# Square sum 0 one tile later, and VectorE's branch remainder and normalise ahead of the takes of the first fill tiles

## The chip, the cores and the metric

The program runs on one core of a Trainium2 chip. The metric is device microseconds of one execution. The kernel before takes 2154.16 us, the median of 3 runs (2152.61 to 2155.45). Five engines run their own instruction streams and meet at semaphores: TensorE (PE, matmuls), VectorE (DVE), ScalarE (ACT), GpSimd (POOL) and SyncE (SP, which here issues the large DMA copies).

## The reference, cut to what matters

The program is two blocks of two layers each on 256 tokens of width 1024, in fp32. The first block has a layer with a gated delta rule and a layer with sparse attention (three branches: compressed, selected, window), each followed by a mixture of experts. The second block has, twice, a SwiGLU network, a mixer with three attention branches, and another SwiGLU network. The change touches the first mixer of block one, the attention of its second, and both mixers of block two:

```
# gated delta layer: the norm of q and k is a sum of squares over each head
q = l2_normalize(qkv[..., :hk]) * (GDN_HEAD_DIM ** -0.5)
g = -jnp.exp(a_log) * jax.nn.softplus(a + dt_bias)
# sparse layer, for each block of 128 queries
o = gt[..., 0:1] * o_cmp + gt[..., 1:2] * o_sel + gt[..., 2:3] * o_win
# mixer of block two, twice
oa = window_sink_attention(...); ob = neighbourhood_attention(...); oc = dense_block_attention(...)
up = jnp.einsum('blnc,ncd->blnd', branches, w_branch)
g = jax.nn.sigmoid(gates.reshape(B, L, N_BRANCH, D_MODEL))
return jnp.sum(g * up, axis=2) @ w_out
```

## The kernel before, in words

Every matmul of a dense layer is computed in fp32 as three products of split operands: weights_high by source_high, weights_high by source_low and weights_low by source_high (L359, L360, L361). A *tile* is 128 outputs of such a layer: 24 matmuls for a contraction of 1024, 12 for one of 512 (the branch products of the mixer). A *panel* is 128 x 2048 fp32 weights, 1 MB, which holds two of the long tiles or four of the short ones. SP streams panels into a ring of three (load_panel, L445); the next load into a slot starts once VectorE has made the remainder of the panel in it. ScalarE rounds a panel to its high part (TileStream.high, L2280), VectorE subtracts that to get the low part (TileStream.low, L2294). Tiles write into three PSUM banks in turn.

What PE waits for at the start of a tile (TileStream.multiply and open):

```
        elif c == 0 and half != 1:
            pe.wait_ge(pr.split_lo.sem, self.split_lo + p + 1)
```

The first tile of a panel (c == 0) waits for that panel's low part. Every tile t also waits until tile t-3 has been taken out of its bank, by ScalarE (evict) or by VectorE (take). Both of these functions, called for the first tile of a panel, begin with making the *next* panel's high or low part. The low part of panel p+1 is therefore made in VectorE's stream at the place where the first tile of panel p is taken.

The gated delta layer (gdn_layer, L2298 on) runs 32 tiles; behind some tiles PE sums squares (square_sum, L2498, one matmul with a matrix of ones), by default the square of tile t-5 behind tile t, and for some tiles the list in summed_behind. The first square sum also waits for VectorE's rows() (L2818), since it writes into a bank that rows() reads.

The attention of the sparse layer (nsa_layer, L3007 on) and the two mixers (hybrid_mixer) work in units, one per group of heads, block of queries and branch: 20 units in the sparse layer, 18 in the first mixer (6 for each branch), 12 in the second (4 for each branch). While a unit's softmax is in work, PE computes dense tiles in between. One turn u of the mixer's loop is, on PE: scores of unit u+2, the tiles of fill[0], weigh(u-1), the transposes of unit u in two parts with the tiles of fill[1] between and fill[2] behind them. On ScalarE: scores out, exponentials of unit u+1, evictions of fill[0], out_high(u-1) (L3927, L3924), then the rest. On VectorE: max_of(u+2), take(fill[0]), out_low(u-1) (L4091), normalise(u+1) (L4072 to L4081), a mask, take(fill[1]) and take(fill[2]). out_low(u-1) waits for out_high(u-1) on ScalarE, that waits for weigh(u-1) on PE, and weigh(u-1) stands in PE's stream behind the tiles of fill[0]. Which tiles stand in which fill is a table written out by hand (FILL for the first mixer, GRID_FILL for the second, NSA_FILL for the sparse layer, with one list of tiles per unit). In the sparse layer the same loop has one fill per unit, and the functions are at L3389 to L3403 (max_of), L3411 to L3418 (normalise) and L3426 (out_low).

Of the kernel before, what the change touches and what calls it, by code (L numbers as in the profile page):

```python
# [2333 lines left out]
def gdn_layer(pr, block, hand):  # L2334
# [12 lines left out]
    with ExitStack() as ctx:  # L2347
# [97 lines left out]
        def _(pe):  # L2445
# [76 lines left out]
                        mm = pe.transpose(bank(K_BANKS[h // 4])[:, h % 4, :], k[:, h, chunk[0]], ident)  # L2522
                mm.then_inc(pe_n.sem, 1)

            summed_behind = {12: [], 13: [7], 14: [8, 9], 15: [10, 11], 16: [12], 17: []}
            pe.wait_ge(pr.ones_set.sem, pr.ones_set.at(2))
            for _ in range(10):
                pe.matmul(ps[:, 2, 0:P], pr.full_ones, pr.full_ones, start=True, stop=True)
# [478 lines left out]
def nsa_layer(pr, block, hand):  # L3007
# [8 lines left out]
    n_units = len(units)  # L3016
    outs = [sum(x.last for x in units[:n]) for n in range(n_units + 1)]
    S_B, T_B, O_B = 3, 5, 7
    with ExitStack() as ctx:
# [339 lines left out]
        def _(dve):  # L3359
# [19 lines left out]
            def max_of(u):  # L3379
                x = units[u]  # L3380
                n, s, row = rows(x, u)
                dve.wait_ge(sm.sem, sm.at(u + 1))
                if u >= 3:
                    dve.wait_ge(tn.sem, tn.at(u - 2))
                if x.pooled:
                    src = ps[:, S_B, 0:P].rearrange("p (h c) -> p h c", h=8)[:, :, 0:x.keys]
                    first = 2 * CMP_BLOCK // 2 - 1 + (0 if x.t else P)
                    near = bias[:, 8 * x.group:8 * x.group + 8, first:first + CMP_STRIDE * (x.keys - 1) + 1:CMP_STRIDE]
                    ins = dve.tensor_tensor(s, src, near, ALU.add)  # L3389
                else:  # L3390
                    src = ps[:, S_B:S_B + 2, :].rearrange("p b (a c) -> p a b c", a=2)[:, :, :, 0:x.keys]
                    for j in range(4):
                        ins = dve.tensor_tensor_reduce(s[:, j, :], src[:, j // 2, j % 2, :], bias[:, 4 * x.group + j, (1 - x.t) * P:SEQ], 1.0, LOWEST,
                                                       ALU.add, ALU.max, row(0)[:, j:j + 1])
                ins.then_inc(sd.sem, 1)
                dve.wait_ge(sd.sem, sd.at(u + 1))
                if x.pooled:
                    ins = dve.tensor_reduce(row(0), s, AX_X, ALU.max, negate=True)
                else:
                    ins = dve.tensor_scalar(row(0), row(0), -1.0, None, ALU.mult)  # L3400
                if x.pooled:
                    do(ins)
                    ins = dve.tensor_tensor(s, s, row(0).unsqueeze(2).to_broadcast([P, n, x.keys]), ALU.add)  # L3403
                ins.then_inc(mx.sem, 1)

            def normalise(u):
                x = units[u]
                n, s, row = rows(x, u)
                dve.wait_ge(ex.sem, ex.at(u + 1))
                if x.pooled:  # L3410
                    do(dve.tensor_reduce(row(1), s, AX_X, ALU.add))  # L3411
                    coef, dst = gate_cmp[:, x.t, 8 * x.group:8 * x.group + 8], probs_cmp[:, 2 * x.group + x.t, :, 0:x.keys]
                else:
                    coef = gate[:, x.t, :].rearrange("p (h b) -> p h b", b=3)[:, 4 * x.group:4 * x.group + 4, x.branch + 1]
                    dst = s
                do(dve.reciprocal(row(2), row(1)))
                do(dve.tensor_tensor(row(2), row(2), coef, ALU.mult))
                dve.tensor_tensor(dst, s, row(2).unsqueeze(2).to_broadcast([P, n, x.keys]), ALU.mult).then_inc(pb.sem, 1)  # L3418

            def out_low(u):  # L3420
                x = units[u]
                if not x.last:
                    return
                dve.wait_ge(po.sem, po.at(outs[u + 1]))
                at, cols = slice(2 * x.group, 2 * x.group + 2), slice(x.t * P, x.t * P + P)
                dve.tensor_tensor(o_lo[:, at, cols], ps[:, O_B, 0:2 * P].rearrange("p (a q) -> p a q", a=2),  # L3426
                                  o_hi[:, at, cols].bitcast(F32), ALU.subtract).then_inc(ol.sem, 1)
# [15 lines left out]
            for u in range(n_units):  # L3443
                if u + 2 < n_units:
                    max_of(u + 2)
                for t in NSA_FILL.get(u, []):
                    take(t)
                if u == n_units // 2:
                    lin.low(dve, 11)
                if u:  # L3450
                    out_low(u - 1)
                if u + 1 < n_units:
                    normalise(u + 1)
            dve.wait_ge(pr.split_hi.sem, lin.split_hi + 13)
            hand.mixer_low(dve, lin.first + 12, hand.more_hi[:, :], hand.more_lo[:, :], pr.split_lo.sem)
            out_low(n_units - 1)
# [49 lines left out]
def hybrid_mixer(pr, block, relay, layer, norm_gain, next_gain):  # L3506
# [6 lines left out]
    per, toks, unit_fill = (4, GRID, GRID_FILL) if final else (6, ALL, FILL)  # L3513
    n_units = 3 * per
# [5 lines left out]
    with ExitStack() as ctx:  # L3520
# [466 lines left out]
        def _(dve):  # L3987
# [78 lines left out]
            def normalise(u):  # L4066
                x = units[u]
                n = 1 if x.meta else 4
                dve.wait_ge(ex.sem, ex.at(u + 1))
                row = lambda m: st[:, u % 3, m, 0:n]  # L4070
                if x.branch == 1:
                    do(dve.tensor_tensor(row(1), row(1), row(3), ALU.add))  # L4072
                do(dve.reciprocal(row(2), row(1)))
                s = scores[:, u % 3, 0:n, 0:x.keys]
                if not x.meta:
                    dve.tensor_tensor(probs_meta[:, u % 2, :, 0:META], s[:, :, 0:META],
                                      row(2).unsqueeze(2).to_broadcast([P, 4, META]), ALU.mult)
                    s = s[:, :, META:L]
                    dve.tensor_tensor(s, s, row(2).unsqueeze(2).to_broadcast([P, 4, SEQ]), ALU.mult).then_inc(pb.sem, 1)
                    return  # L4080
                dve.tensor_tensor(s, s, row(2).unsqueeze(2).to_broadcast([P, n, x.keys]), ALU.mult).then_inc(pb.sem, 1)  # L4081
# [68 lines left out]
            for u in range(n_units):  # L4150
                if u + 2 < n_units:
                    max_of(u + 2)
                for t in unit_fill[u][0]:
                    take(t)
                if u:
                    out_low(u - 1)
                if u + 1 < n_units:
                    normalise(u + 1)
                if u in MASKED:
                    if u == MASKED[0]:  # L4160
                        dve.wait_ge(pr.bias_in.sem, pr.bias_in.at(16 * 32))
                        dve.wait_ge(pr.masks_in.sem, pr.masks_in.at(16))
                    t, half = divmod(MASKED.index(u), 2)
                    some = bias[:, t, 4 * half:4 * half + 4, :]
                    near = pr.const("mask_b")[:, t * SEQ:(t + 1) * SEQ].unsqueeze(1).to_broadcast([P, 4, SEQ])
                    do(dve.tensor_tensor(some, some, near, ALU.add))
                for t in unit_fill[u][1] + unit_fill[u][2]:
                    take(t)
# [100 lines left out]
```

## Time and profile before

| | |
|---|---|
| median of 3 runs | 2154.16 us |
| the profiled execution | 2153.0 us |
| its span | 2151.2 us |
| PE busy | 2111.8 us, 98% |
| DVE busy | 1625.2 us, 76% |
| ACT busy | 1208.1 us, 56% |
| mean granted clock of PE | 0.998 |

PE is busy nearly everywhere; the clock column of the page shows 9 (90% or more of full speed) in every slice. The units of the two mixers lie in the stretches 1090 to 1290 us and 1740 to 1960 us. The span is shorter than the execution's time by 1.8 us, which lie around it.

### The profile page before, as it was taken

To read this page: it belongs to the slowest core of one execution; us is meant where nothing else is said; L and a number is where in the kernel's file an instruction comes from. 1 tells how busy PE (TensorE), PEld (TensorE's weight loads), DVE (VectorE), ACT (ScalarE), POOL (GpSimd) and SP (SyncE) were. 2 spreads that over 40 slices of the span, in tenths; PEclk is the share of its full clock that TensorE was granted. 3 is DMA by queue.
4 is the path that set the end of the run, shared out by engine and by line. 5 is a ranking of instruction groups with operands and counts; after the bars stand their busy time and mean duration, and the time that the engine had idled before them with its cause. 6 is when DMAs were issued, how large, how long until landed. Compare 5 with 4: busy or idle time off the path is not lost.

```text
span 2151.2 us, 39111 instructions
## 1 busy us (share of the span) xinstructions
PE 2111.8 (98%) x15789; PEld 1944.1 (90%) x15789; DVE 1625.2 (76%) x2368; ACT 1208.1 (56%) x1748; POOL 167.7 (8%) x184
## 2 busy tenths in 40 slices
PE   9999999999999999999999999999999999999998
PEld 8988888798788879999988999999999998998887
DVE  6875888856788888777866668777877877668775
ACT  5855777656777766333565544334333466546444
POOL 2131000002000000000600000001000410001000
PEclk9999999999999999999999999999999999999999
DMA  8622699884269984555833346553655663446562
GB/s 234 188 73 78 223 345 328 298 231 148 78 218 344 331 291 150 177 174 177 214 99 118 118 157 216 176 174 122 213 172 176 166 189 101 133 160 206 187 200 82
DMA packets 258954, 401.45 MB, mean 187 GB/s; under 512 B 17209, under 2 KB 204466, under 8 KB 258802
## 3 DMA queue, kind: packets, MB, share of 16 engines
q1 hardware_dynamic: 253522, 385.09, 53.7%
q0 software_dynamic: 5168, 14.17, 2.7%
q8 instruction: 109, 1.79, 0.3%
q14 instruction: 43, 0.35, 0.0%
q10 hardware_dynamic: 112, 0.05, 0.0%
HBM read 390.02 MB, written 7.86 MB: 185 GB/s over the span
## 4 chain that ended last, share of the span: by engine, by line
PE 84%; DVE 8%; ACT 5%; issue 2%; DMA 1%; SPq 0%; DVEq 0%; ACTq 0%
PE psum_banks L359 16%; PE psum_banks L361 16%; PE psum_banks L360 16%; PE psum_banks L368 6%; PE psum_banks L370 6%; PE psum_banks L369 6%; PE psum_banks L377 3%; PE psum_banks L378 2%; DVE weights_low L798 1%; PE psum_banks L3697 1%; DVE weights_low L2294 1%; PE psum_banks L2451 1%; PE psum_banks L1562 1%; PE psum_banks L352 1%; PE psum_banks L2550 1%
## 5 line engine op out<-in xcount | busy, mean ns | idle before, releaser
L359 PE MATMUL psum_banks<-source_high_low,weights_high 128*128 128x272 f32 (+1 forms) x1824 | 529.7, 290 | 1.0 <-DVE source_high_low L645 0.8
L361 PE MATMUL psum_banks<-source_high_low,weights_low 128*128 128x272 f32 (+1 forms) x1824 | 523.3, 287 | 0.0
L360 PE MATMUL psum_banks<-source_high_low,weights_high 128*128 128x272 f32 (+1 forms) x1824 | 523.2, 287 | 0.0
L798 DVE TENSOR_TENSOR weights_low<-weight_ring,weights_high 128x2048 fp32r<-128x2048 f32 x131 | 293.6, 2293 | 81.9 <-ACT weights_high L792 81.8
L359 PEld LDWEIGHTS psum_banks<-source_high_low,weights_high 128*128 128x128 f32 x1824 | 343.5, 188 | 3.8 <-DVE source_high_low L645 1.4
L360 PEld LDWEIGHTS psum_banks<-source_high_low,weights_high 128*128 128x128 f32 x1824 | 344.9, 189 | 0.4
L361 PEld LDWEIGHTS psum_banks<-source_high_low,weights_low 128*128 128x128 f32 x1824 | 343.2, 188 | 0.0
L792 ACT ACTIVATE weights_high<-weight_ring 128x2048 fp32r<-128x2048 f32 x131 | 242.0, 1908 | 165.3 <-PE psum_banks L361 137.8
L2294 DVE TENSOR_TENSOR weights_low<-weight_ring,weights_high 128x2048 fp32r<-128x2048 f32 x92 | 213.7, 2323 | 127.3 <-ACT weights_high L2280 126.8
L2280 ACT ACTIVATE weights_high<-weight_ring 128x2048 fp32r<-128x2048 f32 x91 | 173.7, 1908 | 16.3 <-PE psum_banks L361 16.2
L809 ACT ACTIVATE silu_gate<-silu_gate 128x272 f32<-128x272 f32 (+1 forms) x88 | 37.7, 428 | 252.4 <-DVE silu_gate L829 205.1
L361 PE MATMUL psum_banks<-hidden_high,weights_low 128*128 128x272 f32 x528 | 153.2, 290 | 0.0
L359 PE MATMUL psum_banks<-hidden_high,weights_high 128*128 128x272 f32 x528 | 152.2, 288 | 0.5 <-DVE h L843 0.5
L360 PE MATMUL psum_banks<-hidden_low,weights_high 128*128 128x272 f32 x528 | 152.2, 288 | 0.0
L1898 DVE TENSOR_TENSOR weights_low<-weight_ring,weights_high 128x2048 fp32r<-128x2048 f32 x52 | 119.1, 2291 | 19.0 <-ACT weights_high L1675 18.5
L843 DVE SCALAR_TENSOR_TENSOR h<-psum_banks,h 128x272 f32<-128x272 f32 x264 | 107.7, 436 | 33.5 <-PE psum_banks L361 30.2
L377 PE MATMUL psum_banks<-source_high_low,weights_high 128*128 128x512 f32 x352 | 123.8, 395 | 0.7 <-DVE hidden L822 0.7
L633 POOL TENSOR_TENSOR normed<-normed 128x272 f32<-128x272 f32 (+1 forms) x35 | 36.0, 1027 | 953.6 <-ACT normed L625 951.0
L1675 ACT ACTIVATE weights_high<-weight_ring 128x2048 fp32r<-128x2048 f32 x52 | 99.3, 1913 | 13.1 <-PE psum_banks L370 13.1
L359 PEld LDWEIGHTS psum_banks<-hidden_high,weights_high 128*128 128x128 f32 x528 | 99.4, 188 | 0.9 <-DVE h L843 0.9
L361 PEld LDWEIGHTS psum_banks<-hidden_high,weights_low 128*128 128x128 f32 x528 | 99.5, 188 | 0.0
L360 PEld LDWEIGHTS psum_banks<-hidden_low,weights_high 128*128 128x128 f32 x528 | 99.3, 188 | 0.0
(594 smaller groups left out, 5086.5 us busy)
## 6 DMA issues: line engine op xcount, KB each, us to landing
weight_ring<-ffn_w_in SPq DMA_DIRECT2D x88, 1024.0 KB, 6.9
weight_ring<-w_in SPq DMA_DIRECT2D x48, 1024.0 KB, 5.4
weight_ring<-ffn_w_out SPq DMA_DIRECT2D x44, 1024.0 KB, 5.0
weight_ring<-moe_w_down SPq DMA_DIRECT2D x24, 1024.0 KB, 7.0
weight_ring<-moe_w_gate SPq DMA_DIRECT2D x44, 512.0 KB, 4.7
weight_ring<-moe_w_up SPq DMA_DIRECT2D x44, 512.0 KB, 6.4
weight_ring<-gdn_w_in SPq DMA_DIRECT2D x16, 1024.0 KB, 6.3
more_ring<-moe_w_gate SPq DMA_DIRECT2D x32, 512.0 KB, 4.7
```

The lines of the kernel that those rows point to most:

```text
L359: pe.matmul(out, w_hi, x_hi, start=start, stop=False)
L360: pe.matmul(out, w_hi, x_lo, start=False, stop=False)
L361: return pe.matmul(out, w_lo, x_hi, start=False, stop=stop)
L368: pe.matmul(out, x_hi, w_hi, start=start, stop=False)
L369: pe.matmul(out, x_hi, w_lo, start=False, stop=False)
L370: return pe.matmul(out, x_lo, w_hi, start=False, stop=stop)
L377: pe.matmul(bank.rearrange("p (s c) -> p s c", s=2), w_hi, x_both, start=start, stop=False)
L792: act.activation(split_at(par, part)[0], pr.ring[:, n % RING, :], ACT.Copy).then_inc(hi_n.sem, 1)
L798: dve.tensor_tensor(lo, pr.ring[:, n % RING, :], hi.bitcast(F32), ALU.subtract).then_inc(lo_n.sem, 1)
L1898: dve.tensor_tensor(lo, ring_at(u, part), hi.bitcast(F32), ALU.subtract).then_inc(lo_n.sem, 1)
L2280: act.activation(self.halves(p)[0], self.pr.ring[:, n % RING, :], ACT.Copy).then_inc(self.pr.split_hi.sem, 1)
L2294: dve.tensor_tensor(lo, self.pr.ring[:, n % RING, :], hi.bitcast(F32), ALU.subtract).then_inc(self.pr.split_lo.sem, 1)
```

## The change

Three edits, all of them of order. In the gated delta layer square sum 0 moves from behind tile 5 to behind tile 6, where sum 1 stands. In VectorE's loop over the units of the sparse layer, out_low(u-1) and normalise(u+1) move ahead of the takes of the unit's fill tiles, and in unit 10 ahead of the low part of panel 11. In VectorE's loop over the units of the mixers (one code for both), out_low(u-1) and normalise(u+1) move ahead of the takes of fill[0], and with that ahead of the low part that the first tile of a panel among them makes.

```
-            summed_behind = {12: [], 13: [7], 14: [8, 9], 15: [10, 11], 16: [12], 17: []}
+            summed_behind = {5: [], 6: [0, 1], 12: [], 13: [7], 14: [8, 9], 15: [10, 11], 16: [12], 17: []}
...
             for u in range(n_units):
                 if u + 2 < n_units:
                     max_of(u + 2)
+                if u:
+                    out_low(u - 1)
+                if u + 1 < n_units:
+                    normalise(u + 1)
                 for t in NSA_FILL.get(u, []):
                     take(t)
                 if u == n_units // 2:
                     lin.low(dve, 11)
-                if u:
-                    out_low(u - 1)
-                if u + 1 < n_units:
-                    normalise(u + 1)
...
             for u in range(n_units):
                 if u + 2 < n_units:
                     max_of(u + 2)
-                for t in unit_fill[u][0]:
-                    take(t)
                 if u:
                     out_low(u - 1)
                 if u + 1 < n_units:
                     normalise(u + 1)
+                for t in unit_fill[u][0]:
+                    take(t)
                 if u in MASKED:
```

The streams of ACT, POOL and SP are the same. On PE only the square sum moves. In the gated delta layer PE's stream around the first square sum was this; L2498 is the sum, L359 to L361 are a dense tile's products:

```order
L361 MATMUL psum_banks<-slots,weights_low 128x256
L359 MATMUL psum_banks<-slots,weights_high 128x256
L360 MATMUL psum_banks<-slots,weights_high 128x256
L361 MATMUL psum_banks<-slots,weights_low 128x256
L2498 MATMUL psum_banks<-squares,full_ones 128x256
L359 MATMUL psum_banks<-slots,weights_high 128x256
L360 MATMUL psum_banks<-slots,weights_high 128x256
L361 MATMUL psum_banks<-slots,weights_low 128x256
```

And 24 matmuls further on it is now:

```order
L361 MATMUL psum_banks<-slots,weights_low 128x256
L359 MATMUL psum_banks<-slots,weights_high 128x256
L360 MATMUL psum_banks<-slots,weights_high 128x256
L361 MATMUL psum_banks<-slots,weights_low 128x256
L2498 MATMUL psum_banks<-squares,full_ones 128x256 x2
L359 MATMUL psum_banks<-slots,weights_high 128x256
L360 MATMUL psum_banks<-slots,weights_high 128x256
L361 MATMUL psum_banks<-slots,weights_low 128x256
```

Sum 0 has passed one tile and stands beside sum 1.

In VectorE's stream of the first mixer, unit 8 (L2294 is the low part that the first fill tile makes, L4012 takes a tile, L4091 is out_low, L4072 to L4079 are normalise, L4063 ends the maximum of unit 10 and L4047 begins that of unit 11), before:

```order
L4063 TENSOR_TENSOR softmax_stats<-sinks,softmax_stats 128x1
L2294 TENSOR_TENSOR weights_low<-weight_ring,weights_high 128x2048
L4012 SCALAR_TENSOR_TENSOR normed<-gates,psum_banks 128x272 x2
L4091 TENSOR_TENSOR branch_low<-psum_banks,branch_high 128x2x128
L4072 TENSOR_TENSOR softmax_stats<-softmax_stats 128x4
L4073 RECIPROCAL softmax_stats<-softmax_stats 128x4
L4076 TENSOR_TENSOR meta_probs<-scores,softmax_stats 128x4x16
L4079 TENSOR_TENSOR scores<-scores,softmax_stats 128x4x256
L4012 SCALAR_TENSOR_TENSOR normed<-gates,psum_banks 128x272 x2
L4047 TENSOR_TENSOR scores<-psum_banks,consts_mask 128x272
```

and now:

```order
L4063 TENSOR_TENSOR softmax_stats<-sinks,softmax_stats 128x1
L4091 TENSOR_TENSOR branch_low<-psum_banks,branch_high 128x2x128
L4072 TENSOR_TENSOR softmax_stats<-softmax_stats 128x4
L4073 RECIPROCAL softmax_stats<-softmax_stats 128x4
L4076 TENSOR_TENSOR meta_probs<-scores,softmax_stats 128x4x16
L4079 TENSOR_TENSOR scores<-scores,softmax_stats 128x4x256
L2294 TENSOR_TENSOR weights_low<-weight_ring,weights_high 128x2048
L4012 SCALAR_TENSOR_TENSOR normed<-gates,psum_banks 128x272 x4
L4047 TENSOR_TENSOR scores<-psum_banks,consts_mask 128x272
```

The low part and the first two takes have moved behind out_low and normalise.

In VectorE's stream of the second mixer, unit 8, as a difference (the same names):

```order
 L4058 TENSOR_REDUCE softmax_stats<-scores 128x4
-L2294 TENSOR_TENSOR weights_low<-weight_ring,weights_high 128x2048
-L4091 TENSOR_TENSOR branch_low<-psum_banks,branch_high 128x2x128
-L4073 RECIPROCAL softmax_stats<-softmax_stats 128x4
-L4076 TENSOR_TENSOR meta_probs<-scores,softmax_stats 128x4x16
-L4079 TENSOR_TENSOR scores<-scores,softmax_stats 128x4x256
-L2294 TENSOR_TENSOR weights_low<-weight_ring,weights_high 128x2048
+L4091 TENSOR_TENSOR branch_low<-psum_banks,branch_high 128x2x128
+L4073 RECIPROCAL softmax_stats<-softmax_stats 128x4
+L4076 TENSOR_TENSOR meta_probs<-scores,softmax_stats 128x4x16
+L4079 TENSOR_TENSOR scores<-scores,softmax_stats 128x4x256
+L2294 TENSOR_TENSOR weights_low<-weight_ring,weights_high 128x2048 x2
```

Two low parts that stood around out_low and normalise now follow each other behind them.

## Rows read from the trace of the kernel before

**Rows 1.** The page: busy time and share; copies, KB each, us to landing.
```profile
PE 2111.8 (98%) x15789; PEld 1944.1 (90%) x15789; DVE 1625.2 (76%) x2368; ACT 1208.1 (56%) x1748; POOL 167.7 (8%) x184
...
weight_ring<-gdn_w_in SPq DMA_DIRECT2D x16, 1024.0 KB, 6.3
```
**Rows 2.** PE's waits, whole span: line, released by, total us, times, longest.
```profile
PE psum_banks L2498 <- DVE decay_small L2818: 2.5, 1, 2.5
PE psum_banks L3184 <- DVE scores L3418: 2.4, 2, 1.5
...
PE psum_banks L3180 <- DVE cmp_probs L3418: 1.6, 1, 1.6
...
PE psum_banks L359 <- DVE gates L4012: 0.3, 1, 0.3
```
**Rows 3.** Busy us by window, with PE's granted clock (PEclk).
```profile
core 0: us, PE busy (x) PEld busy (x) DVE busy (x) ACT busy (x) POOL busy (x), PEclk, DMA share, GB/s
...
42.00:44.00 2.00, 2.00 (x11) 2.00 (x11) 1.65 (x1) 0.00 (x0) 0.00 (x0) 0.50 0.98 201
...
554.00:556.00 2.00, 2.00 (x10) 1.17 (x7) 1.37 (x6) 0.28 (x1) 0.00 (x0) 0.50 0.98 323
...
524.00:526.00 2.00, 2.00 (x20) 1.71 (x19) 1.90 (x7) 1.59 (x4) 0.00 (x0) 1.00 1.02 361
```
**Rows 4.** PE's timeline, delta layer: start, us, engine, line, operation [idle before].
```profile
40.49 0.47 PE L359 MATMUL psum_banks<-slots,weights_high 128*128 128x256 f32 x1
...
45.28 0.47 PE L359 MATMUL psum_banks<-slots,weights_high 128*128 128x256 f32 x1
...
48.59 0.47 PE L359 MATMUL psum_banks<-slots,weights_high 128*128 128x256 f32 x1
```
**Rows 5.** DMA in 43 to 44 us: copies issued there, us to landing.
```profile
weight_ring<-gdn_w_in SPq DMA_DIRECT2D x1, 1024.0 KB, 21.4
```
**Rows 6.** DMA in 40 to 66 us: queue, packets, MB, share of the engines.
```profile
q0 software_dynamic: 937, 3.46, 64.2%
```
**Rows 7.** ACT's timeline in the delta layer.
```profile
65.13 1.93 ACT L2280 ACTIVATE weights_high<-weight_ring 128x2048 fp32r<-128x2048 f32 x1
```
**Rows 8.** PE's timeline in the delta layer, square sum 7.
```profile
69.65 0.70 PE L2498 MATMUL psum_banks<-squares,full_ones 128*128 128x256 f32 x2 [0.80 <-ACT squares L2642]
```
**Rows 9.** DVE's timeline in the sparse layer, unit 10.
```profile
549.62 2.29 DVE L2294 TENSOR_TENSOR weights_low<-weight_ring,weights_high 128x2048 fp32r<-128x2048 f32 x1 [1.03 <-ACT weights_high L2280]
...
552.97 0.35 DVE L3389 TENSOR_TENSOR scores<-psum_banks,toeplitz_bias 128x120 f32<-128x120 f32 x1
```
**Rows 10.** DVE's timeline in the first mixer, unit 8.
```profile
1163.72 2.29 DVE L2294 TENSOR_TENSOR weights_low<-weight_ring,weights_high 128x2048 fp32r<-128x2048 f32 x1 [2.43 <-ACT weights_high L2280]
1165.93 0.78 DVE L4012 SCALAR_TENSOR_TENSOR normed<-gates,psum_banks 128x272 f32<-128x272 f32 x2
1166.63 0.42 DVE L4091 TENSOR_TENSOR branch_low<-psum_banks,branch_high 128x256 fp32r<-128x256 f32 x1
...
1168.63 0.78 DVE L4012 SCALAR_TENSOR_TENSOR normed<-gates,psum_banks 128x272 f32<-128x272 f32 x2
```
**Rows 11.** ACT's timeline there: out_high of unit 7's output.
```profile
1164.65 0.38 ACT L3927 ACTIVATE branch_high<-psum_banks 128x256 fp32r<-128x256 f32 x1 [0.96 <-PE psum_banks L3768]
```
**Rows 12.** PE's timeline there: the first matmul of tile 40.
```profile
1167.00 0.37 PE L359 MATMUL psum_banks<-branch_high,weights_high 128*128 128x272 f32 x1
```
**Rows 13.** DVE's timeline in the second mixer, unit 8.
```profile
1854.16 2.29 DVE L2294 TENSOR_TENSOR weights_low<-weight_ring,weights_high 128x2048 fp32r<-128x2048 f32 x1 [1.53 <-ACT weights_high L2280]
1857.73 0.42 DVE L4091 TENSOR_TENSOR branch_low<-psum_banks,branch_high 128x256 fp32r<-128x256 f32 x1 [1.28 <-ACT branch_high L3927]
...
1858.42 1.22 DVE L4079 TENSOR_TENSOR scores<-scores,softmax_stats 128x1024 f32<-128x1024 f32 x1
```
**Rows 14.** PE's timeline there: weigh(7), and the first matmul of tile 47.
```profile
1856.67 0.60 PE L3768 MATMUL psum_banks<-probs_turned,values 128*64 128x256 f32 x4
...
1857.61 0.36 PE L359 MATMUL psum_banks<-source_high_low,weights_high 128*128 128x256 f32 x1
```
**Rows 15.** Line L2294 in the second mixer: duration min/median/max, first and last start.
```profile
L2294 DVE TENSOR_TENSOR weights_low<-weight_ring,weights_high x26: 2284/2293/2295, 1742.2 to 1952.8; 128x2048 fp32r<-128x2048 f32 x26
```

More of the change, by code:

```diff
@@ L2523, in prepare @@
                 mm.then_inc(pe_n.sem, 1)
-            summed_behind = {12: [], 13: [7], 14: [8, 9], 15: [10, 11], 16: [12], 17: []}
+            summed_behind = {5: [], 6: [0, 1], 12: [], 13: [7], 14: [8, 9], 15: [10, 11], 16: [12], 17: []}
             pe.wait_ge(pr.ones_set.sem, pr.ones_set.at(2))
@@ L3445, in _ @@
                     max_of(u + 2)
+                if u:
+                    out_low(u - 1)
+                if u + 1 < n_units:
+                    normalise(u + 1)
                 for t in NSA_FILL.get(u, []):
@@ L3449, in _ @@
                     lin.low(dve, 11)
[L3450 to L3453, printed above, removed]
             dve.wait_ge(pr.split_hi.sem, lin.split_hi + 13)
@@ L4152, in _ @@
                     max_of(u + 2)
-                for t in unit_fill[u][0]:
-                    take(t)
                 if u:
@@ L4158, in _ @@
                     normalise(u + 1)
+                for t in unit_fill[u][0]:
+                    take(t)
                 if u in MASKED:
```

## The prediction

> **What bounds the kernel now.** I read the page first: PE is busy for 2111.8 us, 98% of the span, VectorE for 76% [rows 1]. So a change can win only where PE waits or runs at its lower clock, and can lose wherever VectorE becomes late for PE. Then the list of PE's waits: the three places that the change aims at are the 2.5 us ahead of square sum 0, 2.4 us in two waits ahead of the transposes of the sparse layer and 1.6 us ahead of one of a compressed unit [rows 2]. In the mixers the largest wait of PE is the 0.3 us for a take of gates [rows 2], so there is nearly nothing to win there. Third, the granted clock by windows: it fell to 0.50 (1.2 GHz of 2.4) right behind the wait of 2.5 us and behind that of 1.6 us, and stayed at 1.00 behind the one of 1.5 us [rows 2, 3]. The price of one such fall: the tile that begins at 40.49 is followed by its next at 45.28, 4.79 us, and that one by its next at 48.59, 3.31 us [rows 4]; 1.48 us. Last I took the timelines of PE, ScalarE and VectorE side by side in each unit, and moved the instructions.
>
> **Square sum 0.** Gone are 2.5 us of wait and the fall of the clock behind it, 1.5 us: PE gets to tile 7 about 4.0 us earlier. The cost of the sum itself moves along. What is late next is panel 7. Its copy takes 21.4 us where the median copy of this layer takes 6.3 [rows 1, 5]; while it is under way a store that POOL issued holds 64.2% of the engines' time [rows 6]. The copy is issued behind VectorE's low part of panel 4, which the edit does not touch, so it lands when it did, and ScalarE's high part of that panel begins at 65.13, without a break behind other work [rows 7]. Behind this, in ScalarE's order, stands the square for which PE waits at 69.65 [rows 8]. PE, 4.0 us early, then waits 4.0 us longer there: 0.8 becomes about 5, and a clock fall behind it costs up to 1.5. Ends: -4.0 if the landing gives way, +1.5 if all of it stays and the clock falls for a full tile; I take +1.0, near the second, since the row of the copy is by far the nearest. The Trainium skill (DMA: Bandwidth & Descriptors, Queues, rings and completion order) says that each DMA engine takes turns between the queues that have work, a packet at a time. The trace agrees with it in the 21.4 us of a copy beside the store's 64.2%; by it the copy's landing does not depend on PE.
>
> **Sparse layer.** In unit 3 normalise no longer stands behind a low part of 2.29 us: the wait of 1.5 us goes, and the second of 0.9 us (2.4 less 1.5) becomes shorter or stays. In unit 10 the low part of panel 11 (549.62, 2.29 us) now starts behind out_low and normalise, and with it what follows it, the scores of unit 13 at 552.97 [rows 9]: the wait of 1.6 us at the transpose goes and one of about 2.2 at the next scores comes; the clock falls as before. In unit 6 the low part now waits for out_low, and the maxima come about 0.6 us later. Sum: -1.5 + 0.6 + 0.5, -0.4; ends -5.5 (2.4 + 1.6 + 1.5, all waits and the fall gone) and +1.5 (all replaced, one fall more).
>
> **Mixers: what becomes late.** Where fill[0] holds the first tile of a panel, its take begins with the next panel's low part. In the order before, that low part ran while PE was still in the tiles of fill[0]: VectorE waited for ScalarE's high part and began it at once. Now it stands behind out_low(u-1), and that needs ScalarE's out_high, which needs PE's weigh(u-1), which stands behind all tiles of fill[0]. Two units in full, one of each layer.
>
> First mixer, unit 8, with fills [37, 38], [39], [40]: the low part began at 1163.72 and the takes at 1165.93 [rows 10], PE began tile 40, which writes into tile 37's bank, at 1167.00 [rows 12]. Now out_low(7) waits until ScalarE ends out_high at 1164.65 + 0.38 = 1165.03 [rows 11]; out_low and normalise take 2.00 us (1166.63 to 1168.63), the low part 2.21 (1163.72 to 1165.93), the take of 37 some 0.43 of the two's 0.78 [rows 10]. It ends at 1165.03 + 2.00 + 2.21 + 0.43 = 1169.7, and tile 40 waits 2.7 to 2.8 us.
>
> Second mixer, unit 8, with fills [45, 46], [47], [48]: the low part of the panel that tile 47 opens ran from 1854.16 to 1856.45 [rows 13], and tile 47 began at 1857.61, right behind weigh(7) [rows 14]. Now out_low(7) begins, as before, at 1857.73, normalise ends at 1858.42 + 1.22 = 1859.64 [rows 13], the low part 2.2 to 2.29 us later at 1861.9: tile 47 waits 4.3 us, of which nothing is hidden, since tile 47 is the next thing in PE's stream.
>
> All other units, by the same steps from the same three timelines: a stall wherever the tile that needs the low part or the bank comes less than about 4.5 us behind weigh(u-1). First mixer: tile 24 0.5, 33 1.1, 40 2.8, 44 1.9, 49 0.8, 56 2.6, 60 1.4, together 11.1 us. Second mixer: tile 24 1.3, 33 1.1, 40 2.6, 44 2.5, 47 4.3, 51 4.3, 56 2.0, 60 1.1, together 19.2 us. No stall pays for the next: each is counted from where PE does weigh(u-1), and that moves with PE. These 15 are of the low parts of L2294, 26 of them in the second mixer's stretch at 2.29 us each, none of which becomes shorter [rows 15]. Eight of the 15 stalls (40, 44, 56; 40, 44, 47, 51, 56) are longer than the 1.6 us behind which the clock fell; I charge seven at 1.48, 10.4 us, with 0 and 15 x 1.48 = 22 as ends. What normalise gains in the mixers, being earlier, is worth at most the few tenths that PE waits there now. The Trainium skill (TensorE: Matmul & The Clock Gate, A second HAM failure mode: psum-queue depth-cycling) tells of a kernel whose PE idles briefly and often between groups of matmuls, so that its clock went up and down between the two levels, at a loss in throughput. The two falls here agree with it; the one wait without a fall says that not each counts, and by the rule alone the term would be nearer its upper end.
>
> **The sum.** Against the profiled execution's own 2153.0 us (span 2151.2 and 1.8 around it; 1.2 below the median of the runs): 2153.0 + 1.0 - 0.4 + 11.1 + 19.2 + 10.4 = 2194.3. I predict 2194 us.
>
> **Rivals.** *The clock holds in the mixers*: all stalls come, no fall is added: 2153.0 + 0.6 + 30.3 = 2184. For it speaks the wait of 1.5 us without a fall, against it that most of the eight are longer than any such. *Half the stalls*: ScalarE and VectorE use a stall to run ahead, so that the following unit has its exponentials and maxima early and its low part comes earlier; half the stalls and half the falls: 2153 + 0.6 + 15 + 5 = 2174. Against it: what bounds the low part is weigh(u-1), which cannot run ahead of PE. *GDN's gain stays*: panel 7 lands earlier, or the square gets ahead of it: 4 to 5 us less than the forecast, 2189, inside its range. *Faster*: the mixers' low parts stay hidden, because the tile behind has slack, and the three aimed-at waits go. This is decided by one margin: PE's time from weigh(u-1) to the tile that opens the next panel, against out_high, out_low, normalise and low, 0.38 + 2.0 + 2.2 = 4.6 us. Were the margin above 4.6 in every unit, the gain would be 4.0 (delta layer) + 5.5 (sparse layer) + 0.3: 2143. The row of tile 47 speaks against it with a margin of 0.3 us (1857.61 less the end of weigh at 1857.27). *Nothing moves*: some other wait holds each of these tiles anyway, 2153; PE's 98% speaks against it in the mixers, as there is no such wait there.
>
> **How the numbers follow.** About 0.2%, 4 us, is what a measurement of this kernel can tell from no change. Chances: forecast with its falls, 0.58 (own range 2186 to 2206); clock holds, 0.20; half the stalls, 0.15; nothing, 0.03; faster, 0.04. Range 2168 to 2208: down to the half-stall case with some left out, up to the forecast with all 15 falls and the sparse layer at its worse end (2194 + 12 + 2). Faster 0.04, same 0.03, slower 0.93.
>
> **What would show it.** In the profile after: PE's waits get lines of L359 released by L2294 (weights_low) and by L4012 in the mixers, some 30 us in 15 waits, the largest at 4.3 in the second mixer; windows of granted clock 0.50 in both mixers; the wait ahead of L2498 for L2818 gone and that for L2642 grown from 0.8 to about 5; the 1.5 us of L3184 gone, a wait of about 2 at L3165 or L3170 in unit 10. The prediction is wrong if the waits of L359 in the mixers stay under 5 us, or if the clock rows there stay at 1.00 throughout.

## The result, and the profile after

The changed kernel takes 2196.07 us, the median of 4 runs (2192.12 to 2197.37), against 2154.8 us of the kernel before (median of 4, 2152.61 to 2156.07). The ratio is 1.0189, 95% interval 1.0177 to 1.0201: 41 us slower. The prediction was 2194 us, range 2168 to 2208.

The profiled execution took 2192.12 us, span 2190.3, which is 39.1 us more than the span before. It is the fastest of the four, so that about 2 us of the 41 do not show in this trace. The page's first part of the kernel after:

```profile
PE 2122.8 (97%) x15789; PEld 1952.4 (89%) x15789; DVE 1625.4 (74%) x2368; ACT 1208.8 (55%) x1748; POOL 165.5 (8%) x184
```

Against [rows 1], VectorE's busy time is the same to 0.2 us: no work was added. PE is busy for 11 us longer, with the same instructions, mostly time at the lower clock; the other 28 us are waits. The list of PE's waits after (line, released by, total us, times, longest) has new lines at its head:

```profile
PE psum_banks L359 <- DVE weights_low L2294: 15.7, 9, 4.0
PE psum_banks L359 <- DVE normed L4012: 9.1, 4, 2.6
PE psum_banks L359 <- DVE gates L4012: 6.7, 4, 2.4
...
PE psum_banks L3170 <- DVE scores L3389: 2.6, 2, 2.1
...
PE psum_banks L3170 <- DVE softmax_stats L3393: 1.8, 2, 1.4
...
PE psum_banks L3184 <- DVE scores L3418: 0.7, 1, 0.7
...
PE psum_banks L3180 <- DVE cmp_probs L3418: 0.3, 1, 0.3
```

The waits that the change aimed at [rows 2] are gone or small: that of L2498 for rows() has left the list, L3184 has 0.7 in place of 2.4 us and L3180 0.3 in place of 1.6. The first three lines are the price. Of the 15.7 us, 3.6 belong to the delta layer (below) and 0.2 to the sparse layer; the rest, with the two lines of L4012, is 27.7 us of the mixers. (Such a wait is counted from the modelled end of the matmul before it, and comes out up to 0.25 us shorter than the tile's delay in most of the 15; the table below has the delays.) Unit 8 of the second mixer, which the prediction worked out in full, on ScalarE (the high part of tile 47's panel), VectorE and PE:

```profile
1875.12 1.90 ACT L2280 ACTIVATE weights_high<-weight_ring 128x2048 fp32r<-128x2048 f32 x1
```
```profile
1880.63 0.42 DVE L4091 TENSOR_TENSOR branch_low<-psum_banks,branch_high 128x256 fp32r<-128x256 f32 x1 [5.11 <-ACT branch_high L3927]
...
1881.31 1.22 DVE L4079 TENSOR_TENSOR scores<-scores,softmax_stats 128x1024 f32<-128x1024 f32 x1
1882.45 4.49 DVE L2294 TENSOR_TENSOR weights_low<-weight_ring,weights_high 128x2048 fp32r<-128x2048 f32 x2
```
```profile
1884.79 0.58 PE L359 MATMUL psum_banks<-source_high_low,weights_high 128*128 128x256 f32 x1 [4.04 <-DVE weights_low L2294]
```

VectorE is idle for 5.1 us ahead of out_low, where it idled 1.5 ahead of the low part and 1.3 ahead of out_low before [rows 13]. A wait at the head of its queue now holds up the low part for tile 47, whose high part ScalarE had ended at 1875.12 + 1.90 = 1877.02, 3.6 us ahead of out_low's start. PE pays 4.0 us for it at tile 47.

The granted clock in windows (the number behind the busy times is PEclk), behind the waits of tile 40 and tile 56 of the first mixer, tiles 40, 44, 47 and 51 of the second:

```profile
1174.00:1176.00 2.00, 2.00 (x10) 1.74 (x11) 0.19 (x1) 0.14 (x1) 0.00 (x0) 0.50 1.03 351
...
1238.00:1240.00 2.00, 2.00 (x12) 1.95 (x12) 1.08 (x4) 1.53 (x4) 0.00 (x0) 0.50 1.05 371
...
1858.00:1860.00 2.00, 2.00 (x17) 1.49 (x16) 0.42 (x1) 0.00 (x0) 0.00 (x0) 1.00 0.99 332
1870.00:1872.00 2.00, 2.00 (x20) 1.79 (x18) 0.66 (x2) 0.00 (x0) 0.00 (x0) 1.00 0.75 220
1886.00:1888.00 2.00, 2.00 (x12) 2.00 (x11) 0.94 (x1) 0.00 (x0) 0.00 (x0) 0.50 0.78 285
...
1908.00:1910.00 2.00, 2.00 (x11) 2.00 (x11) 1.04 (x1) 0.00 (x0) 0.00 (x0) 0.50 0.96 307
```

It fell behind five of the eight waits that the prediction had as long (the fifth behind tile 56 of the second mixer); it held behind the 2.6 and 2.4 us of tiles 40 and 44 there and behind the 1.6 us of tile 44 of the first mixer.

In the delta layer the square sum's wait is gone, and a wait of 3.65 us stands at tile 12, behind a high part for which ScalarE waits on a weight copy. ScalarE, then PE, then the copies issued in 34.5 to 36 us:

```profile
58.73 1.91 ACT L2280 ACTIVATE weights_high<-weight_ring 128x2048 fp32r<-128x2048 f32 x1 [2.84 <-DMA weight_ring<-gdn_w_in]
```
```profile
63.02 0.39 PE L359 MATMUL psum_banks<-slots,weights_high 128*128 128x256 f32 x1 [3.65 <-DVE weights_low L2294]
```
```profile
weight_ring<-gdn_w_in SPq DMA_DIRECT2D x1, 1024.0 KB, 23.9
```

The terms of the sum, measured by how much later the same matmul starts in the trace after than in that before:

| term | predicted, us | measured, us |
|---|---|---|
| delta layer, from tile 6 to square sum 7 | +1.0 | -0.7 |
| sparse layer | -0.4 | +0.6 |
| first mixer, 7 waits | +11.1 | +11.0 |
| second mixer, 8 waits | +19.2 | +19.5 |
| clock in the mixers | 7 falls, +10.4 | 5 falls, +7.3 |
| ahead of every changed instruction | | +1.5 |

The measured terms add up to 39.2 us, against the 39.1 by which the span grew. The last line is a fall of the clock at 20 to 22 us, ahead of anything that the change moved; more on it at the end.

### The profile page after: what moved, and what is told of

The parts are those of the page before. It is cut to its first block, busy times and chain, and to the rows that moved or that the text cites. A ratio compares the mean times of both kernels' runs of the same rounds, so it can differ in the third digit from the quotient of the medians.

```text
span 2190.3 us, 39111 instructions
## 1 busy us (share of the span) xinstructions
PE 2122.8 (97%) x15789; PEld 1952.4 (89%) x15789; DVE 1625.4 (74%) x2368; ACT 1208.8 (55%) x1748; POOL 165.5 (8%) x184
## 4 chain that ended last, share of the span: by engine, by line
PE 80%; DVE 11%; ACT 5%; DMA 2%; issue 2%; SPq 0%; DVEq 0%; ACTq 0%
PE psum_banks L359 15%; PE psum_banks L361 15%; PE psum_banks L360 15%; PE psum_banks L368 6%; PE psum_banks L370 6%; PE psum_banks L369 6%; PE psum_banks L377 3%; DVE weights_low L2294 3%; PE psum_banks L378 2%; DMA weight_ring<-gdn_w_in 1%; DVE weights_low L798 1%; PE psum_banks L3697 1%; ACT weights_high L2280 1%; PE psum_banks L1562 1%; PE psum_banks L352 1%
## 5 line engine op out<-in xcount | busy, mean ns | idle before, releaser
L359 PE MATMUL psum_banks<-source_high_low,weights_high 128*128 128x272 f32 (+1 forms) x1824 | 531.5, 291 | 12.8 <-DVE weights_low L2294 11.8
L361 PE MATMUL psum_banks<-source_high_low,weights_low 128*128 128x272 f32 (+1 forms) x1824 | 524.8, 288 | 0.0
L359 PEld LDWEIGHTS psum_banks<-source_high_low,weights_high 128*128 128x128 f32 x1824 | 345.2, 189 | 17.1 <-DVE weights_low L2294 14.0
L361 PEld LDWEIGHTS psum_banks<-source_high_low,weights_low 128*128 128x128 f32 x1824 | 344.7, 189 | 0.0
L2294 DVE TENSOR_TENSOR weights_low<-weight_ring,weights_high 128x2048 fp32r<-128x2048 f32 x92 | 214.5, 2333 | 89.2 <-ACT weights_high L2280 88.9
L2280 ACT ACTIVATE weights_high<-weight_ring 128x2048 fp32r<-128x2048 f32 x91 | 173.7, 1908 | 29.4 <-PE psum_banks L361 26.4
L361 PE MATMUL psum_banks<-hidden_high,weights_low 128*128 128x272 f32 x528 | 153.2, 290 | 0.0
L359 PE MATMUL psum_banks<-hidden_high,weights_high 128*128 128x272 f32 x528 | 152.3, 288 | 0.4 <-DVE h L843 0.4
L359 PEld LDWEIGHTS psum_banks<-hidden_high,weights_high 128*128 128x128 f32 x528 | 99.4, 188 | 0.9 <-DVE h L843 0.9
L361 PEld LDWEIGHTS psum_banks<-hidden_high,weights_low 128*128 128x128 f32 x528 | 99.5, 188 | 0.0
```

What stands on the lines that cost most here:

```text
L359: pe.matmul(out, w_hi, x_hi, start=start, stop=False)
L361: return pe.matmul(out, w_lo, x_hi, start=False, stop=stop)
L2280: act.activation(self.halves(p)[0], self.pr.ring[:, n % RING, :], ACT.Copy).then_inc(self.pr.split_hi.sem, 1)
L2294: dve.tensor_tensor(lo, self.pr.ring[:, n % RING, :], hi.bitcast(F32), ALU.subtract).then_inc(self.pr.split_lo.sem, 1)
```

## The experiments

Each kernel differs from the kernel before only by what its diff shows. Times are medians; the ratio is to the kernel before, with its 95% interval.

**One edit at a time.** Square sum 0 moved alone:

```
-            summed_behind = {12: [], ...
+            summed_behind = {5: [], 6: [0, 1], 12: [], ...
```

> Only square sum 0 is moved. Theory (the weight copies set the end): the wait of 2.5 us and the clock's fall behind it go, 4.0 us, and come back as a wait further on, since the panel that is copied beside POOL's store lands when it did; the time is 2154.8 less 1 to plus 1 us, ratio 0.9995 to 1.0005, and the trace shows a wait of 3 to 5 us at 60 to 70 us. Rival (PE alone sets this stretch): the 4.0 us stay, 2150.8 us, ratio 0.998, with no wait over 1.1 us there.

Measured: 2155.38 us against 2155.05, ratio 0.9999 (0.9990 to 1.0008). PE's wait at tile 12 is the longest of the stretch (waits of PE from 30 to 200 us):

```profile
PE psum_banks L359 <- DVE weights_low L2294: 4.1, 1, 4.1
```

The gain of 4.3 us at tile 7 (against the kernel before it starts 1.5 us later ahead of the edit, and 2.7 us earlier at tile 7) is taken back there and by a fall of the clock behind it. The theory of the copies holds so far; what makes the copy late is tested below.

The sparse layer's order alone (the first hunk of VectorE's loop in the diff of the change):

> Only the order in the sparse layer's units is changed. Theory (waits change place): the 1.5 us at unit 3 and the 1.6 us at unit 10 go, waits of about 1.2 us in the first units and 2.1 us behind unit 10 come; 2154.8 plus 0.6 us, between -1 and +2, ratio 0.9995 to 1.001. Rival (the aimed-at waits were the only ones): 2149.3 us, ratio 0.9975.

Measured: 2156.11 us, ratio 1.0003 (0.9994 to 1.0012). Waits changed place: the 1.5 us at unit 3 and the 1.6 us at unit 10 went, one of 0.2 us at the scores of unit 4 became 1.6 and 2.1 us behind unit 10 came.

The mixers' order alone (the second hunk):

> Only the order in the two mixers is changed. Theory (low parts and takes behind out_low): the 15 waits of the whole change, some 30 us, and five to seven falls of the clock of 1.3 to 1.5 us each: 2154.8 plus 37 to 41, about 2193 us, ratio 1.018. Rival (a part of the loss is made by the two earlier edits or by the shift that they bring): under 30 us, below 2185.

Measured: 2193.24 us, ratio 1.0176 (1.0162 to 1.0190). All 15 waits of the whole change are there, each within 0.03 us of its length in it, and the clock falls behind the same five. The loss of the change is this edit's; the other two cannot be told from nothing.

**What in the mixers' order costs.** The low parts first again, then out_low and normalise, then the takes (take(t, False) leaves out the low part):

```
                 for t in unit_fill[u][0]:
-                    take(t)
+                    lin.low(dve, lin.next_low(t))
                 if u:
                     out_low(u - 1)
                 if u + 1 < n_units:
                     normalise(u + 1)
+                for t in unit_fill[u][0]:
+                    take(t, False)
```

> In the mixers the low parts of the fill[0] tiles stand first again, then out_low and normalise, then the takes; the rest as before. Theory (it is the low part's place behind weigh, out_high and out_low that costs): tiles 24, 33, 49 (first mixer) and 24, 33, 47, 51 (second) do not wait at all, the tiles that wait for a take wait 2.2 us less, some 0.1 to 0.5 us each; 2154.8 plus 1.5 to 2.5 us and no fall of the clock, ratio 1.001. Rival (VectorE is simply late for the takes, which stand behind 2 us more): tiles 40, 44, 56 and 60 still wait 1 to 2.5 us, about 15 us in all with falls, 2170 us, ratio 1.007.

Measured: 2163.68 us, ratio 1.0041 (1.0028 to 1.0055), between the two theories. The seven tiles that waited for a low part wait no more, nor do three of the eight that waited for a take. Five tiles still wait for a take, 1.2 to 2.0 us each, 8.1 us in all, with one fall of the clock. VectorE in unit 8 of the first mixer:

```profile
1164.80 2.29 DVE L2294 TENSOR_TENSOR weights_low<-weight_ring,weights_high 128x2048 fp32r<-128x2048 f32 x1 [2.43 <-ACT weights_high L2280]
1167.01 0.42 DVE L4091 TENSOR_TENSOR branch_low<-psum_banks,branch_high 128x256 fp32r<-128x256 f32 x1
...
1169.03 1.13 DVE L4012 SCALAR_TENSOR_TENSOR normed<-gates,psum_banks 128x272 f32<-128x272 f32 x3
```

I had subtracted the whole 2.2 us of the low part from each of the take waits. The low part ends at 1167.01, about 0.9 us behind out_high (ScalarE, 1165.73 + 0.39 = 1166.12), so putting it first shortens the chain of this unit by 1.3 us and not by 2.2, and the 2.0 us of out_low and normalise stand ahead of the takes as a whole. In the second mixer the waits of tiles 40, 44 and 56 became shorter by 0.5 to 0.7 us only. So the low part's place is the greater share (8.6 us of loss are left of 38), but not all.

Normalise alone ahead, out_low left behind the takes:

```
-                for t in unit_fill[u][0]:
-                    take(t)
-                if u:
-                    out_low(u - 1)
                 if u + 1 < n_units:
                     normalise(u + 1)
+                for t in unit_fill[u][0]:
+                    take(t)
+                if u:
+                    out_low(u - 1)
```

> In the mixers normalise(u+1) alone is moved ahead of the takes of fill[0]; out_low(u-1) stays behind them. Theory (the loss is the wait for weigh and out_high, which holds up the low part; normalise needs only the exponentials, which ScalarE ends before it begins the high part, so it runs in the 1.5 to 2.4 us for which VectorE idled ahead of the low part): no tile waits, 2155 plus or minus 1 us, ratio 1.000. Rival (2 us more of work ahead of the low part and the takes make them late, whatever they wait for): normalise is 1.6 of the 2.0 us, so tiles 40, 44, 47, 51 and 56 still wait 1 to 2 us, 10 us or more, 2165 us, ratio 1.005.

Measured: 2154.02 us against 2154.58, ratio 0.9994 (0.9985 to 1.0003): no loss, and none of the 15 tiles waits. VectorE in unit 8 of the second mixer:

```profile
1854.14 0.17 DVE L4073 RECIPROCAL softmax_stats<-softmax_stats 128x4 f32<-128x4 f32 x1
...
1854.49 1.22 DVE L4079 TENSOR_TENSOR scores<-scores,softmax_stats 128x1024 f32<-128x1024 f32 x1
1855.76 2.29 DVE L2294 TENSOR_TENSOR weights_low<-weight_ring,weights_high 128x2048 fp32r<-128x2048 f32 x1
```

Normalise fills what was VectorE's idle time of 1.53 us ahead of the low part [rows 13]; the low part carries no idle time now and begins at the same place of the unit.

The counterpart, out_low alone ahead:

```
+                if u:
+                    out_low(u - 1)
                 for t in unit_fill[u][0]:
                     take(t)
-                if u:
-                    out_low(u - 1)
                 if u + 1 < n_units:
                     normalise(u + 1)
```

> In the mixers out_low(u-1) alone is moved ahead of the takes of fill[0]; normalise(u+1) stays behind them. Theory (the low part waits for weigh and out_high first, and normalise's 1.7 us come on top): each of the whole change's waits is shorter by normalise's 1.6 to 1.8 us, so tiles 47 and 51 of the second mixer wait 2.3 to 2.6 us, 40, 44 and 56 of both about 0.7 to 1.1 us, the others nothing; 10 to 11 us and one to three falls of the clock of 1.4 us: 2154.6 plus 12 to 15, 2168 us, ratio 1.006. Rival (all of the loss is the wait for out_high): 2190 us, ratio 1.017.

Measured: 2170.10 us against 2154.4, ratio 1.0073 (1.0059 to 1.0087). PE's waits in the second mixer's stretch:

```profile
PE psum_banks L359 <- DVE weights_low L2294: 5.1, 2, 2.6
PE psum_banks L359 <- DVE normed L4012: 1.8, 2, 0.9
PE psum_banks L359 <- DVE gates L4012: 1.8, 2, 0.9
```

Tiles 47 and 51 wait 2.6 us each, and 40, 44, 56 and 60 of both mixers some 0.9 us each (the first mixer's four the same). Where the whole change made a wait over 2 us it is now 1.5 to 1.7 us shorter; the tiles with short waits for a low part do not wait, and only tile 60's is left as it was or nearly so. So the loss starts with out_low, which waits for what PE does behind the fill tiles: alone it costs 15.7 us. Normalise alone costs nothing; behind out_low in the same queue it adds the other 22 of the 38 us.

**Where the square sum's gain goes.** POOL's store of the position table, issued behind tile 27 in place of at 30 to 34 us, without and with the moved sum (its wait and its loop over the two parts become a function of their own, called later):

```
+def store_rpb_out(pr, pool, pad):
+    n_rows = 2 * ROWS - 1
     pool.wait_ge(pr.rpb_in.sem, pr.rpb_in.at(16 * 8 * DEPTH))
     for l in range(DEPTH):
...
+            pool.wait_ge(pr.taken_dve.sem, by_dve(27))
+            store_rpb_out(pr, pool, pad)
```

> Square sum 0 where it was; POOL's store of the position table (rpb_scratch, 3.5 MB) is issued behind tile 27 of the delta layer in place of at 30 to 34 us. Theory (the store holds back the panel, but the square sum's wait is the first limit): the panel copies take under 10 us, the waits at tile 12 and at square sum 7 stay within 1 us, the wait for rows and the fall of the clock stay; 2155 less 0 to 2 us, ratio 0.9995. Rival (the copies set this stretch already): 3 us or more less, ratio 0.9985.

Measured: 2158.20 us against 2154.58, ratio 1.0013 (1.0004 to 1.0022), slower, which neither theory had. The waits up to 70 us are those of the kernel before, so that the late panel cost that kernel nothing there; a new one of 3.8 us stands at 139 us.

> Square sum 0 moved and the store late. Theory (the held-back panel is what took the sum's 4.5 us back): the wait at tile 12 falls from 3.6 or 4.1 to about 1 us and the clock does not fall there; 2155 less 3 to 5 us, ratio 0.998. Rival (ScalarE's and VectorE's own work in that stretch is as late as the panel): within 1 us of before, the wait at tile 12 stays at 3 us or more.

Measured: 2155.74 us, ratio 0.9999 (0.9990 to 1.0008). At tile 12 the theory is right: PE's wait there is 0.7 us, the clock does not fall, and the tile starts 4.3 us earlier, counted from the start of the moved stretch. The time is that of before all the same: the store, now at 103 us, holds up another panel, PE waits 3.2 us at 135 us and the clock falls. ScalarE there, and the copies issued in 105 to 112 us with the queues' shares:

```profile
132.00 1.91 ACT L2284 ACTIVATE weights_high<-weight_ring 128x2048 fp32r<-128x2048 f32 x1 [10.30 <-DMA weight_ring<-gdn_w_o]
```
```profile
q0 software_dynamic: 331, 1.09, 77.7%
q1 hardware_dynamic: 131, 0.13, 5.4%
...
weight_ring<-gdn_w_o SPq DMA_DIRECT2D x1, 1024.0 KB, 26.3
```

A panel took 26.3 us beside the store, and ScalarE waited 10.3 us for it, with the transposes' copies behind it in its queue. So the store was put where nothing is copied, behind POOL's last work of the layer (at 164 us):

```
+            store_rpb_out(pr, pool, pad)
             pool.wait_ge(pr.rpb_out.sem, pr.rpb_out.at(32))
```

> Square sum 0 moved; POOL's store of the position table behind POOL's last work of the delta layer, at about 168 us, where the copy engines are nearly idle for 30 us. Theory (the store holds back whichever panel is copied beside it, and that panel alone takes the sum's gain back): the wait at tile 12 is 0.7 us as in the run with the store at 103 us, the wait of 3.2 us that this run had at 135 us goes too; 2154.6 less 3.5 to 4.5 us, ratio 0.998. Rival (the gain meets another wait in the layer's second part, whatever the store does): within 1.5 us of before.

Measured: 2150.52 us against 2154.4, ratio 0.9981 (0.9972 to 0.9990). The wait at tile 12 is 0.7 us, none came at 135 us: the 4 us stay. The only difference to the run with the sum alone is the store's place, so the store is what took the gain back. The store at the layer's end without the moved sum was not run; that its leaving this stretch gains nothing by itself is concluded from the run with the unmoved sum and the store at 106 us, whose waits up to 70 us are those of the kernel before.

**The sparse layer with normalise alone ahead**, from unit 2 on:

```
+                if 2 <= u < n_units - 1:
+                    normalise(u + 1)
                 for t in NSA_FILL.get(u, []):
                     take(t)
                 if u == n_units // 2:
                     lin.low(dve, 11)
                 if u:
                     out_low(u - 1)
-                if u + 1 < n_units:
+                if u < 2:
                     normalise(u + 1)
```

> In the sparse layer normalise(u+1) alone moves ahead of the takes and of panel 11's low part, and only from unit 2 on; out_low stays where it was. Theory (what normalise waits for is there by then, and out_low ahead of the low part, and the first units' takes, made the new waits): the 1.5 us at unit 3, the 1.6 us at unit 10 and the fall behind it go, a few tenths of the 0.9 us too, no new wait over 0.5 us; 2155 less 4 to 5.5 us, ratio 0.998. Rival (the waits change place whatever goes first): within 1.5 us of before.

Measured: 2151.76 us against 2154.58, ratio 0.9983 (0.9974 to 0.9992): 2.8 us faster, less than the 4 to 5.5 expected. The waits at units 3 and 10 are gone, the 0.9 us is 0.4, and no fall of the clock stands behind unit 10. The last is not shown to be the edit's: the two runs with normalise alone and out_low alone ahead in the mixers still have the 1.6 us at unit 10, and no fall behind it. A wait of 0.8 us at the scores behind unit 10 came, and shorter ones at other scores, of which some stand in traces with this layer untouched too:

```profile
PE psum_banks L3170 <- DVE scores L3389: 1.3, 2, 0.8
...
PE psum_banks L3170 <- DVE softmax_stats L3393: 1.1, 2, 0.6
```

**The best version**: the moved sum, the store at the layer's end, the sparse layer as in the last experiment, and the mixers as they were before.

> The run before this one (sum moved, store at the layer's end) with normalise alone ahead in the sparse layer from unit 2 on; the mixers as before. Theory (the two gains lie in separate stretches and add): 2154.6 less 4 less 2.8, 2147.8 us, ratio 0.9968. Rival (the gain in the delta layer is not kept): 2151.5 us, ratio 0.9985.

Measured: 2148.94 us against 2154.4, ratio 0.9970 (0.9958 to 0.9982). It is faster than the kernel before by 5.5 us and than the changed one by 47. The gains add within the interval.

## Why the prediction came out, step by step

*The mixers' low parts and takes.* This was the step on which the sign hung, and it held: the 15 tiles named wait, and no other in the mixers by more than 0.3 us; 30.5 us of delay against 30.3 predicted. The two units worked in full came out at 2.8 (tile 40, predicted 2.7 to 2.8) and 4.3 (tile 47). The experiments add what the sum did not need: that out_low is the cause and normalise free by itself. The rival of half the stalls falls: no unit caught up on another.

*The clock.* Right in kind, mis-sized by the number of falls: I charged seven at 1.48 us, there were five, of 1.5, 1.5, 2.1, 1.4 and 0.8 us, 7.3 us in all. Longer waits are not surer to bring one: 2.6 us at tile 40 of the second mixer brought none, 2.5 us at tile 40 of the first did. Nor does one and the same wait always do it: the 1.6 us of unit 10 in the sparse layer stand in nine of the thirteen traces of this case (one for each kernel), with a fall behind them in seven. The Trainium skill (TensorE: Matmul & The Clock Gate, A second HAM failure mode: psum-queue depth-cycling) tells of short, frequent idle times between groups of matmuls behind which the clock goes up and down; the rows agree that it can, and also show three of eight waits behind which it did not. What decides it stays open.

*The delta layer.* The step failed in its place and its instruction. I let panel 7 be late and PE wait for ScalarE's square at 69.65. It was panel 6, and the wait is at tile 12; that at the square is gone, where I had it grow from 0.8 to about 5 us. The reason is the store's time. POOL issues it when its loads have landed (start, us, then in brackets the idle time ahead); the kernel after, then the kernel before:

```profile
29.85 3.42 POOL L2164 DMA_DIRECT2D rpb_scratch<-rpb_rows  x2 [1.39 <-DMA rpb_rows<-rpb_b]
```
```profile
34.27 3.41 POOL L2164 DMA_DIRECT2D rpb_scratch<-rpb_rows  x2 [5.96 <-DMA rpb_rows<-rpb_b]
```

The store came 4.4 us earlier and met the copy of panel 6, which took 23.9 us. This is not the change's doing: with the store in its first place it was issued at 29.8 to 32.2 us in seven of nine traces, with the sum moved or not, and panel 6 took 23.9 to 26.4 us in all seven. The trace of before, from which I read, is one of the two with the store at 34 us. Whether panel 7 would then be the one that PE waits for was not seen: no trace has the moved sum and so late a store. In the mechanism (a copy held back by the store takes the gain back) the step was right, and the size came near, -0.7 against +1.0, within the ends given; that it came near with another panel late is in part luck.

*The sparse layer.* Predicted -0.4, measured +0.6, also within its ends. The waits at units 3 and 10 went as said and one of 2.1 us came behind unit 10 as said. Missed was unit 0: its take's low part now stands behind normalise, the maximum of unit 3 behind both, and the scores of unit 4 wait 1.4 us for that. Of these, 1.1 us are not the order's alone: that low part took 3.39 us where 2.29 is its usual time. VectorE, then POOL after, then POOL before:

```profile
509.87 3.39 DVE L2294 TENSOR_TENSOR weights_low<-weight_ring,weights_high 128x2048 fp32r<-128x2048 f32 x1
```
```profile
509.69 1.42 POOL L3100 TENSOR_TENSOR normed<-normed,gain_rows 128x512 f32<-128x512 f32 x1
```
```profile
507.53 3.42 POOL L3098 TENSOR_TENSOR normed<-normed,gain_rows 128x512 f32<-128x512 f32 x1
```

POOL's product had begun 0.18 us ahead of the low part, and the low part is longer by 1.10 us. Before, the low part began at 507.51, 0.02 us ahead of POOL's product, and POOL's was the one that took 3.42 in place of 1.3 us. In the thirteen traces it is always the one of the two that began second: the low part in the two with this order (3.39 and 3.38 us), POOL's product in the eleven others (3.41 to 3.42).

The sum's misses are 3.1 us too much for the clock, 1.7 too much for the delta layer, 1.0 too little for the sparse layer and 0.2 for the waits in the mixers; 1.5 us of the measured trace are not the change's. In the sum they partly cancel, by luck, so that its closeness says less than the table.

## What to carry to other kernels

Ahead of moving an instruction forward in an in-order queue, ask what it waits for: if that is produced by the same engine that the instructions behind it feed (here PE's weigh, behind the fill tiles), the whole queue waits with it, and its own length is the smaller part. Moving only the half whose input has long been there (normalise) uses idle time and cost nothing. And a gain ahead of a transfer that lands late is no gain until the transfer is moved too: look for what else is on the copy engines at that time.

## What the runs showed of the hardware

Beside POOL's store a copy from SP's queue got far less than half of the copy engines' time: in 105 to 112 us of the run with the moved sum and the late store, SP's queue had 5.4% of their time and POOL's 77.7%. The first 1 MB panel issued beside the store took 20.7 to 26.9 us in eleven traces, where one alone takes about 5.7. The Trainium skill (DMA: Bandwidth & Descriptors, Queues, rings and completion order) says that an engine takes turns between queues by the packet; the trace agrees that both queues move in the same stretch, and shows that the shares are not equal: 331 packets with 1.09 MB in all against 131 with 0.13 MB. By these figures a packet of the store is about 3.3 KB and one of SP's queue 1.0 KB, an estimate, so that part of the difference lies in the size and part in the number of packets.

A low part on VectorE and a product on POOL do not run side by side at full speed, as the rows of the sparse layer's unit 0 show (a low part of 3.39 us in place of 2.29, a product of POOL of 3.42 in place of 1.3). The Trainium skill (Trainium Architecture — The Big Picture, What this means for kernel authors) calls the pair of memory ports that the two engines share an exclusive lock and not a division of bandwidth; the trace agrees, as only the one that began second became longer.

The start of the program varies from one execution to another, whatever the kernel: the store's issue lay between 29.8 and 34.3 us in the nine traces with the store in its first place, and in ten of the thirteen traces the clock fell to 0.50 around 20 us, which cost 1.5 us in the trace of after. The two traces with the store as late as 34 us are two of the three without that fall. The trace of before has it at 1.00 there, that of after at 0.50, in a stretch that the change does not touch:

```profile
20.00:22.00 2.00, 2.00 (x17) 1.82 (x17) 0.00 (x0) 1.97 (x6) 2.00 (x4) 1.00 1.09 365
```
```profile
20.00:22.00 2.00, 2.00 (x11) 2.00 (x11) 0.00 (x0) 1.85 (x5) 1.93 (x4) 0.50 1.08 360
```

What decides it was not tried; it is as large as some of the terms above, so single traces of this kernel are to be compared stretch by stretch and not by their ends.
